# The first weight slab from ScalarE's queue, and four weight pieces stored slab by slab

### What is the reference?

```python
for i in range(DEPTH):          # DEPTH = 1
    x = x + 0.5 * swiglu(rmsnorm(x, ffn1_norm[i]), ffn1_w_gate[i], ffn1_w_up[i], ffn1_w_down[i])
    hm = rmsnorm(x, mix_norm[i])
    x = x + sink_window_attention(hm, attn_w_qkv[j], attn_b_qkv[j], attn_sinks[j], attn_w_o[j], attn_b_o[j])
    x = x + 0.5 * swiglu(rmsnorm(x, ffn2_norm[i]), ffn2_w_gate[i], ffn2_w_up[i], ffn2_w_down[i])
return rmsnorm(x, final_norm)

def swiglu(h, w_gate, w_up, w_down):
    return (jax.nn.silu(h @ w_gate) * (h @ w_up)) @ w_down
```

### What does the change do?

The load of slab 0 of piece 0 leaves SyncE's list and is issued by ScalarE right behind `cols`. The first four pieces are stored slab by slab, `[SLABS, P, HALF]` in the same 1 MB, so that a slab is one run of 256 KB; `slab` gives the view, and `load_first` reads by it. Semaphores, buffers, sizes and everything behind the loads are as before.

```diff
+        def slab(n, k):
+
+            return weights[n].rearrange("p j c -> (p j) c")[k * P:(k + 1) * P, :]
+
         @block.sync
         def _(sp):
             def load_first(n, k):
-                sp.dma_start(raw[n][:, k, :], weights[n, :, k, :]).then_inc(first_loaded[n][k], 16)
+                sp.dma_start(raw[n][:, k, :], slab(n, k)).then_inc(first_loaded[n][k], 16)
 
             for n in range(SLAB_WISE):
                 for k in range(SLABS):
                     if n < 2 and k % 2 == 0:
                         load_x(2 * n + k // 2)
-                    load_first(n, k)
+                    if (n, k) > (0, 0):
+                        load_first(n, k)
...
             act.dma_start(cols[:, :], cols_in).then_inc(cols_loaded, 16)
+            act.dma_start(raw[0][:, 0, :], slab(0, 0)).then_inc(first_loaded[0][0], 16)
             act.wait_ge(constants_ready, 1)
...
+    weights[:SLAB_WISE] = weights[:SLAB_WISE].transpose(0, 2, 1, 3).reshape(SLAB_WISE, P, SLABS, HALF)
```

### What did one profiled run look like?

The page is one execution under the profiler, slowest core; times in us unless marked ns, Lnnn a source line. Parts: engine busy times, 40 slices in busy tenths (PEclk is TensorE's granted clock), DMA queues, the critical chain, the costliest instruction groups (busy, mean ns, idle before and its releaser), DMA issues.

```text
span 323.9 us, 4743 instructions; the slowest of 8 cores (317.6 to 323.9 us)
## 1 busy us (share of the span) xinstructions
PE 303.4 (94%) x1437; PEld 248.8 (77%) x1437; DVE 245.6 (76%) x295; ACT 210.8 (65%) x282; POOL 2.3 (1%) x9
## 2 busy tenths in 40 slices
PE   5799799999999999999999979799899999999992
PEld 4577588888888888888889859577678888888882
DVE  1595889896667777585448786797999999987954
ACT  2668496767755556743447686867598687777822
POOL 2000000000000000000000000000000000000000
PEclk9999799999999999999999989999999999999998
DMA  6999999985679965567609795448999999999801
GB/s 59 305 272 350 343 325 317 355 292 193 242 253 283 353 250 212 195 242 259 232 29 325 205 350 162 129 151 278 322 332 335 340 340 345 336 341 336 312 2 66
DMA packets 15416, 83.95 MB, mean 259 GB/s; under 512 B 1760, under 2 KB 2656, under 8 KB 6432
## 3 DMA queue, kind: packets, MB, share of 16 engines
q1 hardware_dynamic: 15104, 83.43, 77.5%
q10 hardware_dynamic: 288, 0.22, 0.2%
HBM read 83.12 MB, written 0.52 MB: 258 GB/s over the span
## 4 chain that ended last, share of the span: by engine, by line
PE 76%; DMA 7%; issue 5%; DVE 4%; SPq 4%; ACT 3%; DVEq 0%; ACTq 0%
PE bank L347 71%; DMA raw<-weights 7%; SPq L300 3%; PE bank L437 1%; DVE lo_w L927 1%; PE bank L568 1%; PE bank L593 1%; SPq L297 1%; ACT shifted L708 1%; PE bank L440 0%; ACT probs L759 0%; PE bank L479 0%; PE bank L547 0%; PE bank L532 0%; PE bank L520 0%
## 5 line engine op out<-in xcount | busy, mean ns | idle before, releaser
L927 DVE TENSOR_TENSOR lo_w<-raw,hi_w 128x2048 fp32r<-128x2048 f32 x69 | 156.3, 2287 | 22.6 <-ACT hi_w L684 22.5
L684 ACT ACTIVATE hi_w<-raw 128x2048 fp32r<-128x2048 f32 x69 | 130.5, 1915 | 22.5 <-DMA raw<-weights 22.3
L347 PE MATMUL bank<-hi_w,xT 128*128 128x512 f32 x384 | 112.6, 408 | 4.3 <-ACT hi_w L693 4.1
L347 PEld LDWEIGHTS bank<-hi_w,xT 128*128 128x128 f32 x384 | 72.7, 195 | 20.4 <-issue 5.9
L347 PE MATMUL bank<-lo_w,xT 128*128 128x512 f32 x192 | 52.0, 393 | 0.0
L347 PE MATMUL bank<-hi_w,hT 128*128 128x512 f32 (+1 forms) x188 | 48.2, 378 | 0.0
L347 PEld LDWEIGHTS bank<-lo_w,xT 128*128 128x128 f32 x192 | 36.2, 189 | 7.8 <-issue 0.2
L347 PEld LDWEIGHTS bank<-hi_w,hT 128*128 128x128 f32 x188 | 33.9, 188 | 6.3
L347 PE MATMUL bank<-hi_w,xT_halo 128*128 128x512 f32 x88 | 35.8, 407 | 0.0
L732 ACT ACTIVATE silu<-bank,stat 128x256 f32<-128x256 f32 x22 | 10.4, 472 | 35.8 <-PE bank L347 32.6
L347 PE MATMUL bank<-lo_w,hT 128*128 128x512 f32 (+1 forms) x94 | 27.7, 376 | 0.0
(11 more groups left out here) (138 smaller groups left out, 251.0 us busy)
## 6 DMA issues: line engine op xcount, KB each, us to landing
raw<-weights SPq DMA_DIRECT2D x69, 1024.0 KB, 8.4
raw<-weights SPq DMA_DIRECT2D x16, 256.0 KB, 9.1
raw<-weights SPq DMA_DIRECT2D x6, 512.0 KB, 11.5
rows<-rows_in SPq DMA_DIRECT2D x1, 1792.0 KB, 12.8
x_in<-x_turned_in SPq DMA_DIRECT2D x4, 192.0 KB, 7.4
x_main<-x_own SPq DMA_DIRECT2D x1, 512.0 KB, 21.5
out_dram<-scaled SPq DMA_DIRECT2D x2, 160.0 KB, 2.1
x_halo<-x_before SPq DMA_DIRECT2D x1, 256.0 KB, 22.2
```

The source lines that it names most:

```text
L347: return pe.matmul(bank[:, part], lhs, rhs, start=first, stop=last, skip_group_check=True)
L684: act.activation(hi_w[n % HI_RING][:, :, :], raw[n % RAW_RING][:, :, :], ACT.Copy).then_inc(hi_done, 1)
L927: dve.tensor_tensor(lo_w[n % RAW_RING][:, :, :], raw[n % RAW_RING][:, :, :], hi_w[n % HI_RING][:, :, :].bitcast(F32), ALU.subtract).then_i ...
```

### How fast was the old version?

| what | value |
|---|---|
| median of 3 runs | 325.58 us (325.56 to 325.87) |
| profiled execution | 325.44 us; span of its slowest core 323.9 us |
| spans of the 8 cores | 317.6 to 323.9 us |
| TensorE busy, slowest core | 303.4 us (94% of the span) |
| VectorE, ScalarE busy | 245.6 us (76%), 210.8 us (65%) |
| read from memory, per core | 83.12 MB, 258 GB/s over the span |

### What was expected?

The prediction took piece 4's landing on the late cores as the bound. From 325.58 us it summed 0 for the issue, 0 for the first slab and -1.2 for the pace to 324.4 us, range 322.0 to 327.4.

### Faster or slower?

New time over old: 0.9895, so faster.

The changed kernel takes 323.56 us (median of 5 runs, 320.14 to 330.27), the kernel before 325.58 us beside it (5 runs, 324.98 to 326.04): a ratio of 0.9895, with a 95% interval of 0.9857 to 0.9932. It is 1.05% faster, some 3.4 us.

A forecast was written before the change was run, and what follows sets the result against it.

The forecast's parts named there:

- What bounds the kernel: Landing of piece 4, the first whole piece, on the late cores ends the run; TensorE is back 5.2 us later.
- without a gap worth naming: On core 0, TensorE was said to run on like this once back at 34.42 us, after piece 4's landing.
- paced by bytes: Piece 4's landing depends on bytes queued ahead, not issue: 16 slabs and four chunks of x; 15.46 us on core 0.
- The issue at 0: Moving one issue from SyncE to ScalarE: worth 0.45 us at most per place, taken as 0 on piece 4's landing.
- The first slab at +0.2 us: Slab 0 beside x's chunk and slab 1: TensorE's first matmul 0.2 us later, covered by its standing still, so 0.
- The pace at -1.2 us: Slabs stored as single runs move faster, filling slow stretches before piece 4's landing: 0.8 to 1.6 us, middle 1.2.
- Nothing moves: Rival: neighbouring cores share memory's rate, or the slow stretches belong to the run's start; 325.6 us, chance 0.30.
- More than the hollow: Rival: the first 8 us also recover, 4.4 us on core 3's landing; TensorE then binds; 322.1 us, chance 0.10.
- Sixteen openings: Rival: each slab pays a fixed price for opening fresh memory, sixteen times, not four; +1.6 us, 327.2 us, chance 0.20.

The follow-up runs named there:

- queue_only: Kernel before with only slab 0 of piece 0 issued by ScalarE instead of SyncE, memory order as before: 323.55 us, ratio 0.9986.
- own_tensor: Kernel before with its first four pieces read from a tensor of their own, old order, rows 8 KB apart, no pad: 324.46 us, ratio 1.0014.
- piece0_only: Kernel before with piece 0 alone stored slab by slab, pieces 1 to 3 as before, SyncE issuing all: 323.33 us, ratio 0.9984.
- both_again: The whole changed kernel run once more, on the same chip as its two halves, against the kernel before: 319.55 us, ratio 0.9855.

### Why was the prediction right or wrong?

The forecast was 324.4 us, 0.36% below the median before; the kernel came out 1.05% below it. The sign was right, and the forecast gain is a third of the measured one.

*What bounds the kernel* was right in the main. Before, the three cores with the landing of piece 4 on their chain (cores 0, 3 and 5, at 323.9, 323.9 and 323.1 us) are the three longest; after, the one core with it is the longest. The 5.2 us between landing and TensorE's return recur on core 7. In all the profiles here 31 cores have that landing on their chain, and what follows behind it is 289.9 to 292.7 us on 30 of them, so the span does move with the landing. The exception is core 0 before, with 294.7: "without a gap worth naming" was wrong there, as its clock fell to the half level once more at 192 us. And "paced by bytes" holds only in part: by 26 us cores 0 and 3 before had moved 5.76 and 5.74 MB, and piece 4 landed 3.3 us apart on them, with the picture seen on core 7 after the change: on core 3 rows of whole pieces were read for 7.8 us beside rows of slabs, on core 0 for 3.3.

*The issue at 0* was right: queue_only is at 0.9986. Here the Trainium skill's "DMA: Bandwidth & Descriptors", section "Issuing engines are not separate DMA queues", agrees with the run: a second issuing engine brought the time nothing that can be measured.

*The first slab at +0.2 us* was wrong: in the changed profile it is taken up at 5.8 to 7.9 us, 0.9 to 3.3 us earlier than before on each core. The prediction judged the queue half, for which nothing of the sort came (8.5 to 9.3 us), and took the first slab's slowness for a part of the start; it goes with how the slab lies in memory, and by own_tensor with the tensor that it lies in. That the term counts for nothing came out right by luck, for a reason that the prediction didn't have: the time saved at the start is lost again in the slabs after it (piece0_only), not covered by a gap of TensorE.

*The pace at -1.2 us* is the step that failed, by its size and its place. The prediction put the loss into the hollow from 12 to 15 us and said "I take the middle, 1.2 us", between 0.8 and 1.6. On the cores that it reasoned from, the hollow did fill in part: core 0 moved 258 GB/s in it and core 3 296, as its own sign asked (250 or more on the late cores). On the core that was late now it moved 217, and over all cores no more than before (275 against 290 on the mean). So the sign came true where it was looked for, and the gain didn't come from there. The layout half alone measures 0.982, that is 5.8 us of 324.2. Two errors made the term small. It took 307 and 329 GB/s, the pace of the later stretch, for the most that can be reached, where kernels with slabs in one run move 334 to 348 from 15 to 26 us (with whole pieces in the later part of it). And it charged the layout with the stretches that look bad on one core, where it costs something in all that is read that way: the mean over the cores from 15 to 26 us is 305 GB/s before, 291 and 294 with pieces 1 to 3 in the old order under a mended start or another tensor, and 320 to 346 in each kernel in which their slabs lie otherwise. Of the 3.4 us measured, then, the layout gives all; that the whole change shows less than the layout alone agrees with both_again, and is only partly settled.

*Nothing moves* (0.30) fell. Its doubt, that what one neighbour wins the other loses, found no support: with the layout alone cores 2 and 3 move 338 + 342 = 680 GB/s together from 15 to 26 us, above the 633 of the later stretch. The Trainium skill's "HBM Reference", section "Specifications (TRN2)", with about 358 GB/s for each of two, leaves room for these 680.

*More than the hollow* (0.10; 322.1 us) came nearest in time, as 0.9895 of 325.58 is 322.2 us, and had its signs on half of the cores: the first slab at 6 to 7 us on three and before that on one, over 200 GB/s from 2 to 8 us on four. Its mechanism fell too. Recovering the first 8 us is worth nothing by itself, as piece0_only shows. The prediction's argument against it, that slabs 1 to 3 "lie just as far apart and run fast", was the same misreading: 362 GB/s on core 3 from 8 to 12 us stand behind 81 from 2 to 8; that the fast stretch only catches up on the slow one is my reading, and no run shows it.

*Sixteen openings* (0.20) fell: with four times as many runs of memory, slabs arrive sooner, and the time is shorter.

### What carries over to other kernels?

Where a tile is read in parts, lay the parts out so that each is one run, for all parts that a bound follows from and not for the first alone; mending only the first moved the loss to the next. Size such a loss over the whole stretch that is read the same way and over all cores, not by the deepest hollow of one, and look at landings beside rates: two cores moved the same bytes, and the same piece landed 3 us later on one. And test the halves of a change apart: here one half held all of the gain, and leaving out the other made the kernel no slower.

### What was not expected?

The distance between rows of 2 KB tells in how soon the last of the 16 slabs lands (lowest to highest over the cores): at 8 KB by 22.0 to 28.5 us (the kernel before, queue_only and own_tensor), at 8.5 KB by 22.7 to 24.2, at 4 KB by 21.3 to 22.0, and side by side by 20.3 to 21.8 in the two runs of the layout alone. The rates from 15 to 26 us have the same order: 291 to 308 GB/s at 8 KB (means of the cores), 320, 336 and twice 340; the rows themselves are the same. Rows of slabs and rows of the whole pieces behind them are read beside each other for 5.5 us on the mean of the cores before, for 1.3 with the layout alone. Why rows 8 KB apart are the worst of the four is open: neither the span alone nor a power of two as such explains it. Against a copy with no pad, 512 bytes of pad took the ratio from 1.0014 to 0.989. In the old order one of the first two slabs is late: slab 0 in the `weights` tensor (it lands at 8.3 to 9.9 us), slab 1 in a tensor of its own (8.7 to 9.5 us on seven cores, 6.1 on the other). Even side by side slab 1 lands only at 6.4 to 8.8 us (second run of the layout alone). Why it moves with the tensor was not settled; no run shows that it costs time while pieces 1 to 3 lie in the old order.
